# The experts of the first 128 tokens fetched row by row instead of computed densely

### What is the reference?

```python
def peer_ffn(h, w_q, sub_keys, u_tab, v_tab):      # h: (512, 1024); tables: 16384 x 1024
    ...
    def one_chunk(hb):                             # 128 tokens
        C = hb.shape[0]
        q = (hb @ w_q).reshape(C, PEER_HEADS, 2, PEER_DK_HALF)
        s = jnp.einsum('thpd,hpnd->thpn', q, sub_keys).astype(jnp.float32)
        sv, si = lax.top_k(s, PEER_TOPK)           # 8 heads, 2 x 128 keys, top 16
        cand = sv[:, :, 0, :, None] + sv[:, :, 1, None, :]
        cidx = si[:, :, 0, :, None] * PEER_NKEYS + si[:, :, 1, None, :]
        ...
        fv, fpos = lax.top_k(cand, PEER_TOPK)
        eidx = jnp.take_along_axis(cidx, fpos, axis=-1).reshape(C, PEER_HEADS * PEER_TOPK)
        g = jax.nn.softmax(fv, axis=-1).reshape(C, PEER_HEADS * PEER_TOPK)
        u = u_tab[eidx]                            # 128 experts of each token
        a = jax.nn.gelu(jnp.einsum('ted,td->te', u, hb).astype(jnp.float32), approximate=False)
        coef = (g * a).astype(hb.dtype)
        vv = v_tab[eidx]
        return jnp.einsum('te,ted->td', coef, vv)
```

### What does the change do?

The dense path now handles tokens 128 to 511 only, so its products have 384 columns, there are 96 spread steps instead of 128 (a stash after every fourth), and the scratch tensors shrink. For tokens 0 to 127, each on a partition of its own, GpSimd gathers the row of `peer_u` of each of the 128 chosen experts (128 indirect DMAs of 128 rows of 4 KB, through four slots); VectorE multiplies each with the token's activations and sums it up. After GELU and gates, 128 indirect DMAs gather the rows of `peer_v`; VectorE scales two of three and adds them up, and the third is scaled by ScalarE and added up by GpSimd. This work is dealt out over the steps of the expert stage: the dot products over the first 61 blocks, the weighted rows over 61 later ones. TensorE turns the 128 tokens into rows before and the two sums back at the end. One fetch slot takes the place of the rotary cosine table, so the load of the second layer's tables comes later.

```diff
+FETCHED = P
+DT = S - FETCHED
+DENSE = slice(FETCHED, S)
+FETCH_SLOTS = 4
...
         tasks = []
-        for n, q0 in enumerate(range(tb * P, (tb + 1) * P, 4)):
+        for n, q0 in enumerate(range(max(tb * P, FETCHED), (tb + 1) * P, 4)):
             tasks.append(("spread", q0, 3))
             if n % STASH_EVERY == STASH_EVERY - 1 and left:
                 tasks.append(("stash", left.pop(0), 1))
-        for t, stage in skew([x[2] for x in tasks]):
+        for t, stage in skew([x[2] for x in tasks]) if tasks else ():
             yield (*tasks[t][:2], stage)
...
+def pool_adds(s):
+
+    return s % 3 == 2
+
+
+def fetched_work():
+
+    half = NKEYS // 2 - 3
+    work = {i: [("dot", s) for s in range(HK * i // half, HK * (i + 1) // half)] for i in range(half)}
+    work[half + 1] = [("weigh", 0)]
+    for i in range(half):
+        work.setdefault(half + 1 + i, []).extend(
+            ("scale" if pool_adds(s) else "acc", s) for s in range(HK * i // half, HK * (i + 1) // half))
+    return work
...
         act_hl = [(act_r[:, c, 0, :], act_r[:, c, 1, :]) for c in range(DC)]
+        act_dense = [(hi[:, DENSE], lo[:, DENSE]) for hi, lo in act_hl]
+
+        y_tok, h_tok = act_f[:, :, 0, 0:P], act_f[:, :, 1, 0:P]
+        y2_tok = h_tok
...
+        lists_at = ARENA - 3 * HK - (FETCH_SLOTS - 1) * D
+        pos[0] = lists_at
+        g_tok, a_tok = view(HK), view(HK)
+        expert_u = view(HK).bitcast(U32)
+        cos_sin = CONSTS["cos"][0]
+        fetch_mem = [view(D) for _ in range(FETCH_SLOTS - 1)] + [consts[:, cos_sin:cos_sin + D]]
...
             weights_to(first["a_w_in"] + AHEAD + 1)
+
+            w.wait_ge(*at("acc", HK - 1))
+            e.dma_start(consts[:, cos_sin:cos_sin + 2 * S], ins["tables2"]).then_inc(*up("tables_in", 0, 16))
...
+            def tokens_by_rows():
+
+                w.wait_ge(*at("ident_r", 0))
+                for half in range(2):
+                    b = bank(("h_tok", half), ("h_tok", half))
+                    for c in range(half * 4, half * 4 + 4):
+                        for k in range(2):
+                            last = e.matmul(b[:, c % 4 * P:(c % 4 + 1) * P], act_hl[c][k][:, 0:P], ident_r[:, :],
+                                            start=k == 0, stop=k == 1)
+                    last.then_inc(*up("h_turned", half))
...
             for step in gate_steps():
                 if step[0] == "stash":
-                    linear(place["peer_u", step[1]], ("stash", step[1]), act_hl, "x1", ("gelu", step[1]), hold=True)
+                    linear(place["peer_u", step[1]], ("stash", step[1]), act_dense, "x1", ("gelu", step[1]), hold=True)
...
-                    linear(place["peer_u", i], ("up", i), act_hl, "x1", ("dense_gelu", i))
+                    linear(place["peer_u", i], ("up", i), act_dense, "x1", ("dense_gelu", i))
+                elif step == ("begin", NKEYS - EG):
+                    w.wait_ge(*at("acc", HK - 1))
+                    w.wait_ge(*at("pool_acc", HK - 3))
+                    for half in range(2):
+                        b = bank(("y_tok", half), ("res", ("fetched", half * 4 + 3)))
+                        for c in range(half * 4, half * 4 + 4):
+                            for k, y in enumerate((y_tok, y2_tok)):
+                                last = e.matmul(b[:, c % 4 * P:(c % 4 + 1) * P], y[:, c, :], ident, start=k == 0, stop=k == 1)
+                        last.then_inc(*up("y_turned", half))
...
                             w.wait_ge(*at(*ev))
-                        e.tensor_tensor(hot_raw_mem[:, rk], lanes, i_t[:, q0:q0 + 4].unsqueeze(2).broadcast_to(wide),
+                        e.tensor_tensor(hot_raw_mem[:, rk], lanes, i_t[:, q:q + 4].unsqueeze(2).broadcast_to(wide),
                                         ALU.is_equal).then_inc(*up("hot_raw", q0))
                     for ev in j_before:
                         w.wait_ge(*at(*ev))
-                    e.tensor_tensor(hot_j_mem[:, jk], lanes, j_t[:, q0:q0 + 4].unsqueeze(2).broadcast_to(wide),
+                    e.tensor_tensor(hot_j_mem[:, jk], lanes, j_t[:, q:q + 4].unsqueeze(2).broadcast_to(wide),
                                     ALU.is_equal).then_inc(*up("hot_j", q0))
 
 
             for n in (len(STASHED) - 3, len(STASHED) - 2, len(STASHED) - 1):
                 w.wait_ge(*at(f"stash{n % 3}_out", n))
-            for n in (S // GT - 2, S // GT - 1):
...
+            def fetched(kind, s):
+
+                if kind == "weigh":
+                    w.wait_ge(*at("a_gelu", 0))
+                    e.tensor_tensor(a_tok, a_tok, g_tok, ALU.mult).then_inc(*up("weighed", 0))
+                    return
+                key = ("u" if kind == "dot" else "v", s)
+                k = fetch_ring.of(key)
+                row = fetch_mem[k].rearrange("p (c n) -> p c n", c=DC)
+                w.wait_ge(*at(f"fetch{k}_in", key))
+                if kind == "dot":
+                    w.wait_ge(*at("h_tok", 1))
+                    e.scalar_tensor_tensor(row, row, 1.0, h_tok, ALU.mult, ALU.mult,
+                                           accum_out=a_tok[:, s:s + 1]).then_inc(*up("dot", s))
+                    return
+                w.wait_ge(*at(*(("acc", s - 1 - pool_adds(s - 1)) if s else ("weighed", 0))))
+                if s:
+                    last = e.scalar_tensor_tensor(y_tok, row, a_tok[:, s:s + 1], y_tok, ALU.mult, ALU.add)
+                else:
+                    last = e.tensor_scalar(y_tok, row, a_tok[:, 0:1], None, ALU.mult)
+                last.then_inc(*up("acc", s))
...
@@ -1350,16 +1443,25 @@
                     a3 = a.rearrange("p (b t) -> p b t", t=GT)
                     e.tensor_tensor(a3, a3, gate_mem[gk][:, :, i % EG, :], ALU.mult).then_inc(*up("gated", i))
                     k, before = coef_ring.take(i, ("down", (i0, DC - 1)))
+                    for x in work.get(i, ()):
+                        if x[0] != "scale":
+                            fetched(*x)
                     low_half(("coef", i), a, [coef_mem[:, k, j, :] for j in range(2)], before)
...
                     weights_to(used + AHEAD + 1)
+                    if st_[1] == NKEYS - EG:
+                        for c in range(DC):
+                            w.wait_ge(*at("y_turned", c // 4))
+                            e.scalar_tensor_tensor(res[:, c, 0:P], bank_of(("y_tok", c // 4))[:, c % 4 * P:(c % 4 + 1) * P],
+                                                   mod[:, 40 + c:41 + c], res[:, c, 0:P], ALU.mult,
+                                                   ALU.add).then_inc(*up("res", ("fetched", c)))
...
-                    e.scalar_tensor_tensor(res[:, c, :], bank_of(("down", i0, c)), mod[:, 40 + c:41 + c], res[:, c, :],
-                                           ALU.mult, ALU.add).then_inc(*up("res", ("down", i0, c)))
+                    e.scalar_tensor_tensor(res[:, c, DENSE], bank_of(("down", i0, c))[:, 0:DT], mod[:, 40 + c:41 + c],
+                                           res[:, c, DENSE], ALU.mult, ALU.add).then_inc(*up("res", ("down", i0, c)))
...
+                    a = (sq_mem[:, back_ring.of(i), 0:DT] if i in STASHED else whole_mem[:, up_ring.of(i), 0:DT])
                     high_half(("coef", i), a, coef_mem[:, coef_ring.of(i), 0, :], at("gated", i), down_before(i))
+                    for kind, s in work.get(i, ()):
+                        if kind == "scale":
+                            k = fetch_ring.of(("v", s))
+                            w.wait_ge(*at("weighed", 0))
+                            w.wait_ge(*at(f"fetch{k}_in", ("v", s)))
+                            e.activation(fetch_mem[k], fetch_mem[k], ACT.Copy,
+                                         scale=a_tok[:, s:s + 1]).then_inc(*up("scaled_row", s))
+                    if ("dot", HK - 1) in work.get(i, ()):
+                        w.wait_ge(*at("dot", HK - 1))
+                        e.activation(a_tok, a_tok, ACT.Gelu).then_inc(*up("a_gelu", 0))
...
+            def add_row(s):
+                k = fetch_ring.of(("v", s))
+                row = fetch_mem[k].rearrange("p (c n) -> p c n", c=DC)
+                w.wait_ge(*at("scaled_row", s))
+                if s > 2:
+                    w.wait_ge(*at("pool_acc", s - 3))
+                    last = e.tensor_tensor(y2_tok, row, y2_tok, ALU.add)
+                else:
+                    last = e.tensor_copy(y2_tok, row)
+                last.then_inc(*up("pool_acc", s))
+
+
+
+            w.wait_ge(*at("listed", 0))
+            for kind, table, used_by in (("u", ins["peer_u_rows"], "dot"), ("v", ins["peer_v"].rearrange("a p d -> (a p) d"), "acc")):
+                for s in range(HK):
+                    by = "pool_acc" if kind == "v" and pool_adds(s) else used_by
+                    k, before = fetch_ring.take((kind, s), (by, s))
+                    for ev in before:
+                        w.wait_ge(*at(*ev))
```

(74 more changed lines are left out.)

32 lines of the change are left out of this document (15 added, 17 removed).

### What does the profiler show before the change?

One profiled execution on the slowest core, in us unless ns is written; L12 is line 12 of the kernel. 1 busy time (PEld: TensorE's weight loads), 2 busy tenths in 40 slices (PEclk: granted clock), 3 DMA queues, 4 the chain that ended last, 5 costly groups with the idle time before them and its releaser, 6 DMA issues.

```text
span 3430.8 us, 35309 instructions
## 1 busy us (share of the span) xinstructions
PE 3025.3 (88%) x13276; PEld 2373.2 (69%) x13276; DVE 1872.7 (55%) x3997; ACT 1141.3 (33%) x2315; POOL 62.3 (2%) x70
## 2 busy tenths in 40 slices
PE   4786579798889899999999999999999898878887
PEld 2463357686678688888888888868888678744445
DVE  5566647878875555556555544444444332265553
ACT  2222323264565333323323323332222221223342
POOL 0010000000000000000000000000000000010000
PEclk8898689899999899999999999999999996789999
DMA  5214212243444443444434433313223221100001
GB/s 185 70 55 137 72 74 74 86 151 132 148 172 157 163 153 126 150 150 142 150 131 157 135 123 120 106 57 99 95 96 98 71 82 68 49 7 13 13 13 43
DMA packets 154777, 353.80 MB, mean 103 GB/s; under 512 B 10480, under 2 KB 77552, under 8 KB 152176
## 3 DMA queue, kind: packets, MB, share of 16 engines
q1 hardware_dynamic: 145392, 305.40, 26.9%
q10 hardware_dynamic: 9216, 46.14, 3.5%
HBM read 303.27 MB, written 48.23 MB: 102 GB/s over the span
## 4 chain that ended last, share of the span: by engine, by line
PE 78%; DVE 14%; ACT 4%; issue 2%; DMA 1%; SPq 0%; ACTq 0%; DVEq 0%
PE banks L657 65%; PE banks L765 3%; PE banks L845 2%; DVE small L1158 1%; PE banks L699 1%; ACT arena L1704 1%; PE banks L971 1%; DVE weights_r L1021 1%; ACT arena L1558 1%; DVE ring_mem L1065 1%; PE banks L908 1%; DVE arena L1166 1%; PE banks L948 1%; DMA ring_mem<-in_ada_w 1%; PE banks L904 1%
## 5 line engine op out<-in xcount | busy, mean ns | idle before, releaser
L657 PE MATMUL banks<-act_r,weights_r 128*128 128x512 f32 x6384 | 1517.4, 398 | 87.7 <-DVE weights_r L1021 47.9
L657 PEld LDWEIGHTS banks<-act_r,weights_r 128*128 128x128 f32 x6384 | 1217.2, 192 | 361.9 <-issue 53.4
L1021 DVE TENSOR_TENSOR weights_r<-ring_mem,weights_r 128x512 fp32r<-128x512 f32 x581 | 376.9, 692 | 671.2 <-ACT weights_r L1522 671.0
L657 PE MATMUL banks<-arena_r 128*128 128x512 f32 x3072 | 710.8, 392 | 10.3 <-DVE arena_r L1021 10.3
L657 PEld LDWEIGHTS banks<-arena_r 128*128 128x128 f32 x3072 | 578.6, 188 | 136.1 <-DVE arena_r L1021 11.9
L1522 ACT ACTIVATE weights_r<-ring_mem 128x512 fp32r<-128x512 f32 x581 | 331.6, 621 | 629.0 <-PE banks L657 347.5
L1558 ACT ACTIVATE arena<-banks 128x512 f32<-128x512 f32 (+4 forms) x301 | 158.2, 537 | 320.5 <-PE banks L657 165.6
L1522 ACT ACTIVATE arena_r<-ring_mem 128x512 fp32r<-128x512 f32 x256 | 146.5, 623 | 241.1 <-PE banks L657 126.2
L1361 DVE SCALAR_TENSOR_TENSOR res<-banks,mod,res 128x512 f32<-128x512 f32 x256 | 178.4, 744 | 87.8 <-PE banks L657 87.8
L1021 DVE TENSOR_TENSOR arena_r<-ring_mem,arena_r 128x512 fp32r<-128x512 f32 x256 | 163.9, 688 | 24.6 <-ACT arena_r L1522 24.3
L1612 ACT ACTIVATE arena<-banks,small 128x128 f32<-128x128 f32 (+3 forms) x176 | 92.5, 526 | 246.3 <-DVE small L1158 246.2
(11 more groups left out here) (169 smaller groups left out, 2338.2 us busy)
## 6 DMA issues: line engine op xcount, KB each, us to landing
ring_mem<-in_peer_u SPq DMA_DIRECT2D x128, 512.0 KB, 6.1
ring_mem<-in_peer_v SPq DMA_DIRECT2D x128, 512.0 KB, 6.1
gates_scratch<-arena ACTq DMA_DIRECT2D x16, 2048.0 KB, 6.6
arena<-gates_scratch SPq DMA_DIRECT2D x32, 1024.0 KB, 6.8
ring_mem<-in_a_w_in SPq DMA_DIRECT2D x64, 512.0 KB, 3.6
ring_mem<-in_ada_w SPq DMA_DIRECT2D x48, 512.0 KB, 3.8
gelus_scratch<-arena ACTq DMA_DIRECT2D x48, 256.0 KB, 2.2
sq_mem<-gelus_scratch SPq DMA_DIRECT2D x48, 256.0 KB, 5.4
```

Source lines behind the costliest of these rows:

```text
L657: last = e.matmul(out_, a, b, start=start and n == 0, stop=stop and n == len(pairs) - 1)
L1021: last = e.tensor_tensor(lo, src[:, piece], hi.bitcast(F32), ALU.subtract)
```

### How long did it take before?

| | |
|---|---|
| time, median of 3 runs | 3429.4 us (3426.16 to 3432.24) |
| profiled execution | 3432.64 us, span 3430.8 us |
| PE / DVE / ACT / POOL busy | 3025.3 / 1872.7 / 1141.3 / 62.3 us |
| L657 (linears, down-products) on the chain of waits | 65% of the span |
| HBM read, written | 303.27 MB, 48.23 MB |
| a 512 KB weight load (peer_u or peer_v), issue to landing | 6.1 us median |
| mean granted TensorE clock | 0.938 of full |

### Faster or slower?

The edit cost 2.4% of the run time.

The kernel became slower: 3513.04 us (3509.77 to 3517.32) against 3430.82 us before on the same chips, ratio 1.0239, 95% interval 1.0217 to 1.0260. The profile's span is 3509.8 us.

A forecast was written before the change was run, and what follows sets the result against it. The prediction took TensorE as the bound where the change acts, with the expert stage's first half becoming DMA-bound and GpSimd pacing its second. Sum: 3429 - 118 (expert stage) - 65 (gate stage) + 15 (turning tokens) = 3261 us; predicted 3260, range 3150 to 3410.

The forecast's parts named there:

- the expert stage's length: Expert stage, 1132 to 2270 us before: expected at about 1020 us instead of 1138, 118 us less.
- The rest of the kernel: Outside the expert stage: about 65 us saved in the gate stage, 15 us added for turning tokens in and out.
- A matmul of 384 columns: Expert stage on TensorE: 0.75 of 228 = 171 ns each, saving 285 us at most over 4992 matmuls.
- the 340 extrapolated: Expert stage's DMA: 136 GB/s at a share of 0.40 extrapolates to 340 GB/s, so its bytes take at least 815 us.
- A weighted row: Expert stage on VectorE: 214 added row operations of about 1.3 us each, making its work some 800 us.
- a sum: Expert stage on GpSimd: 43 sums at 2.6 us each, with up to 100 us more on VectorE beside GpSimd.
- The strongest way to slower: Four slots, VectorE's rows in order: over 4.9 us per fetch makes the stage 1260 us, kernel about 3500; slower: 0.15.
- GpSimd as the pace of the second half: Expert stage's second half: GpSimd's turn takes some 12 us per three rows, 510 us for 128; PE needs about 445.
- DMA bytes as the bound of the first half: Expert stage's first half, where stashed experts need only 24 matmuls, becomes DMA-bound; 256 fetches add 134 MB.

### Why was the prediction wrong?

The kernel was forecast to take 3260 us and took 3513 us, 2.4% slower than before instead of 5% faster.

**The main cause** is a closed loop through SyncE's queue. SyncE issues DMAs in one order, and in that order the reloads of stored GELUs and gates wait for VectorE to be done with an earlier block. The weight loads behind them wait too, and VectorE's next work waits for these loads. Before the change the same waits were there, in the shadow of TensorE's 144 matmuls per four blocks, 32.8 us. The change made the loop longer (row operations of 1.2 to 1.3 us each within VectorE's order, weight loads that land beside the fetches) while it made TensorE's part shorter. The loop then took 40.8 us per four blocks, and TensorE idled up to 9 us in it. The proof is an edit that removes no work: with both reloads issued two blocks later in SyncE's order the changed kernel took 3244.8 us instead of 3513.0, 0.9446 of the time before. With the GELU reload alone moved it took 3383.4 us. The kernel before was not run with the new order; it had little to win, since 1122 of 1138 us of its chain in this stage lay on TensorE.

**The step that failed** is the expert stage's length: 1020 us instead of 1138, so 118 us less, where it grew by 149 us. It was worked out from totals and one GpSimd path (TensorE's matmuls, DMA bytes, VectorE's operations, GpSimd's turn of fetch and sum) as if everything else would overlap whenever no engine was over-full. The wait of the weight loads behind SyncE's two reloads was put at nothing without a reason: the prediction never looked at SyncE's waits. They stood in the trace before (here 1132 to 2270 us, line numbers of that kernel):

```profile
SPq L604 <- DVE arena_r L1021: 370.9, 45, 16.7
SPq L596 <- DVE sq_mem L1351: 273.5, 24, 17.7
```

SyncE spent 644 of 1138 us in these two groups alone (after the change 544 and 315 us), released by VectorE, the very engine to which the change gives 214 operations. They cost nothing to speak of while TensorE was busy 99%, and the change took that slack away from both sides.

**The other terms were near.** With both reloads later the stage took 1044 us against 1161 before, 117 less, where 118 less was forecast; an agreement to 1 us is partly luck, for a part of it is off by 30 (the weighted rows took 540 us against 510). The rest of the kernel was 70 us shorter after the change, against 65 less 15 forecast. A matmul of 384 columns took 8.49 / 48 = 0.177 us near full clock against 0.171. The DMA engines moved 317 GB/s at a share of 0.89, so about 356 GB/s for a full one against the 340 extrapolated. A weighted row took VectorE 1.28 us where undisturbed, a sum took GpSimd 2.56 us in the mean, against 1.3 and 2.6 (for 42 rows, not 43).

**The strongest way to slower** was put as follows: with four slots only, each fetch with its issue and use takes over 4.9 us, and the kernel about 3500 us. The time fits, the mechanism does not. VectorE hardly waited for fetched rows (2.9 us in all for 96 of the dot products, by their group in the kernel after: count, busy, mean ns, idle before), while GpSimd waited 709 us for VectorE to free a slot (waits: total us, times, longest):

```profile
L1412 DVE SCALAR_TENSOR_TENSOR arena<-arena,act_f 128x1024 f32<-128x1024 f32 x96 | 114.8, 1222 | 2.9 <-DMA arena<-in_peer_u_rows,arena 2.9
```

```profile
POOL arena L2009 <- DVE arena L1412: 709.1, 37, 367.9
```

(368 us of the 709 are a single wait, before the stage.) For the weighted rows of the second half VectorE waited 21 us in all. The fetches were mostly ahead of their use; what came late was the weights.

**GpSimd as the pace of the second half** was another step: its turn of landing, scaling, sum and next issues was put at some 12 us per three rows, 510 us for 128. That half, with the weighted rows, took 612 us, but the first, with the dot products and without any GpSimd sum, 618. With all sums given back to VectorE the kernel took 3494.8 us, 18 us less. The wait was real, the pace of the changed kernel was not GpSimd's. It came into sight once SyncE's order was mended: with both reloads later the weighted rows took 540 us, and of the chain there 111 us are landings of fetched rows, 57 GpSimd and 32 ScalarE, beside 189 on TensorE and 113 on VectorE. One such turn (start and length, kernel with both reloads later):

```profile
1590.47 5.03 DMA arena<-in_peer_v,arena
1595.50 0.02 issue
1595.52 1.16 ACT arena L1864
1596.69 0.07 issue
1596.76 2.40 POOL act_f L1998
1599.16 0.15 issue
1599.31 0.95 POOL consts L2012
```

**DMA bytes as the bound of the first half** did not hold for the changed kernel: with one eighth of the fetched bytes it still took 3364.6 us, and with all of them and a better order 3244.8 us. In the latter the DMA engines come near it, with a share of 0.89 over the 415 us of the dot products, but TensorE holds 250 of these on the chain and landings of fetched rows 41.

**The clock** fell along with it, but the loss is not shown to come from there. The granted clock was 0.82 and 0.88 in the two halves, against 0.99 before. A run of 87 down-matmuls took 16.84 us in one cycle of four blocks and, after 9.05 us of idling, 17.47 us in another, against 15.36 us in the kernel with both reloads later, where the clock was 0.92 to 0.98. TensorE's runs in the kernel after, start and length:

```profile
1451.54 16.84 PE L694 MATMUL banks<-arena_r 128*128 128x384 f32 x87 [1.90 <-DVE arena_r L1081]
...
1900.74 17.47 PE L694 MATMUL banks<-arena_r 128*128 128x384 f32 x87 [9.05 <-DVE arena_r L1081]
```

The matmuls got slower beside the idling, and most of the clock was back in the kernel where TensorE idled less. But over about the first 96 blocks, 1054 to 2010 us, no matmul is on the chain of waits, so there their 1.5 to 2.1 us more per run cost nothing that the trace shows. Only for the last 32 blocks, 2010 to 2349 us at a clock of 0.93, does TensorE hold 143 of 339 us of the chain. Its five longest pieces there are some 12 us longer than at the pace of the kernel with both reloads later, an estimate from 19.53 us for 111 such matmuls. No run isolates the clock.

What stays open: without any fetched rows the stage takes 954 us, with them and both reloads later 1044 us. The chain names fetched rows' landings, VectorE and GpSimd; how the 90 us divide among them was not measured.

### What carries over to other kernels?

Totals per engine bound a stage from below only; before trusting them, follow the queue that issues the loads and ask for each wait in it what stands behind it and which engine releases it. A wait that is harmless while the bound engine is busy 99% becomes the bound when a change shortens that engine's part and gives work to the one that releases the wait. When afterwards every engine has slack, move waits in the issuing order before moving work: here two kinds of reload issued two blocks later in it were worth 268 us. And read the chain before blaming a slower engine: one that is not on it can run slower for nothing.

### What did the runs show of the hardware?

An indirect DMA of 128 rows of 4 KB held GpSimd for 1.0 to 1.4 us (medians of its groups) and landed after 5.8 to 7.5 us. In the kernel with both reloads later GpSimd issued 62 of them in 200 us, one in 3.2 us, beside the weight loads and at 316 GB/s in all.

GpSimd's sums stretch VectorE's operations that run beside them. Weighted rows in the kernel after (duration min/median/max in ns):

```profile
L1417 DVE SCALAR_TENSOR_TENSOR act_f<-arena,act_f x63: 1271/1281/3383, 1688.4 to 2282.9; 128x1024 f32<-128x1024 f32 x63
```

The median is untouched and the longest is 2.1 us more than it, somewhat less than a GpSimd sum (2.56 us in the mean). That looks like single operations waiting for a sum rather than all of them running slower; the trace shows only their lengths. The Trainium skill ("SBUF — State Buffer", section "Who interferes with whom") says that a VectorE instruction with two SBUF inputs contends with a GpSimd instruction that reads SBUF; this trace agrees. With all sums on VectorE the same operation took 1281 ns in the mean and never more than 1287.
